# The order of eight projection tiles: one for all tokens and one for the own tokens in turns

**Profiler page.** One profiled execution on the slowest core, in us unless ns is written; L12 is line 12 of the kernel. 1 busy time (PEld: TensorE's weight loads), 2 busy tenths in 40 slices (PEclk: granted clock), 3 DMA queues, 4 the chain that ended last, 5 costly groups with the idle time before them and its releaser, 6 DMA issues.

```text
span 1277.4 us, 23093 instructions; the slowest of 8 cores (1264.5 to 1277.4 us)
## 1 busy us (share of the span) xinstructions
PE 1201.5 (94%) x9365; PEld 911.6 (71%) x9365; DVE 868.9 (68%) x1458; ACT 626.3 (49%) x808; POOL 3.1 (0%) x10
## 2 busy tenths in 40 slices
PE   5997989999999999999999889998999999998997
PEld 5997989899989999988887544444555555444544
DVE  5795334344265766665666678778999988777786
ACT  4501112114342433333334566657888877666665
POOL 0000000000000000000000000000000000000000
PEclk9999999999999999999999999999999999999999
DMA  8837545344187853544445899999999999999996
GB/s 266 280 117 222 158 135 168 95 138 144 50 279 220 258 154 119 193 143 137 155 161 184 273 324 329 319 327 309 329 330 335 331 324 336 340 326 330 332 337 229
DMA packets 105949, 304.51 MB, mean 238 GB/s; under 512 B 13134, under 2 KB 35182, under 8 KB 105330
## 3 DMA queue, kind: packets, MB, share of 16 engines
q1 hardware_dynamic: 84176, 277.61, 66.5%
q10 hardware_dynamic: 21668, 25.43, 6.7%
HBM read 293.67 MB, written 9.33 MB: 237 GB/s over the span
## 4 chain that ended last, share of the span: by engine, by line
PE 58%; DMA 24%; DVE 11%; ACT 3%; issue 2%; SPq 2%; ACTq 0%; DVEq 0%
PE gp L1930 14%; PE gp L2258 12%; DMA work<-in_w_down 11%; PE gp L2273 5%; DVE lo L411 5%; DMA raw<-in_w_in 5%; PE mp L1239 4%; PE gp L1222 4%; PE gp L1239 4%; PE mp L1222 3%; DMA raw<-in_w_up 3%; DMA raw<-in_w_down 3%; ACT hi L2157 2%; PE mp L1408 2%; DMA work<-in_w_q 2%
## 5 line engine op out<-in xcount | busy, mean ns | idle before, releaser
L411 DVE TENSOR_TENSOR lo<-work,hi 128x1024 fp32r<-128x1024 f32 x267 | 322.8, 1223 | 60.2 <-ACT hi L2157 55.3
L2157 ACT ACTIVATE hi<-raw 128x1024 fp32r<-128x1024 f32 x183 | 193.3, 1058 | 341.2 <-DMA raw<-in_w_in 103.1
L2157 ACT ACTIVATE hi<-work 128x1024 fp32r<-128x1024 f32 x267 | 279.8, 1059 | 99.3 <-DMA work<-in_w_down 37.6
L1930 PE MATMUL gp<-hi,own_parts 128*65 128x512 f32 x832 | 264.2, 399 | 12.8 <-DVE lo L411 7.6
L411 DVE TENSOR_TENSOR lo<-raw,hi 128x1024 fp32r<-128x1024 f32 x183 | 221.8, 1219 | 55.1 <-ACT hi L2157 53.8
L2258 PE MATMUL gp<-x_parts,hi 128*128 128x260 f32 x1088 | 200.3, 286 | 3.2 <-DVE lo L411 3.1
L1930 PE MATMUL gp<-hi,hidden_parts 128*65 128x512 f32 x512 | 162.1, 398 | 14.4 <-DVE lo L411 13.9
L1930 PEld LDWEIGHTS gp<-hi,own_parts 128*65 128x65 f32 x832 | 108.5, 137 | 93.5 <-issue 13.5
L2258 PEld LDWEIGHTS gp<-x_parts,hi 128*128 128x128 f32 x1088 | 168.9, 190 | 6.1 <-issue 3.5
L1930 PE MATMUL gp<-lo,own_parts 128*65 128x512 f32 x416 | 164.3, 395 | 0.0
L2258 PE MATMUL gp<-x_parts,lo 128*128 128x260 f32 x544 | 154.2, 283 | 0.0
(11 more groups left out here) (375 smaller groups left out, 1593.4 us busy)
## 6 DMA issues: line engine op xcount, KB each, us to landing
work<-in_w_up SPq DMA_DIRECT2D x96, 512.0 KB, 13.2
work<-in_w_down SPq DMA_DIRECT2D x96, 512.0 KB, 18.8
raw<-in_w_in SPq DMA_DIRECT2D x79, 512.0 KB, 5.0
raw<-in_w_v SPq DMA_DIRECT2D x32, 512.0 KB, 3.9
raw<-in_w_up SPq DMA_DIRECT2D x32, 512.0 KB, 13.8
raw<-in_w_down SPq DMA_DIRECT2D x32, 512.0 KB, 19.1
raw<-in_w_k SPq DMA_DIRECT2D x29, 512.0 KB, 4.6
work<-in_w_out SPq DMA_DIRECT2D x24, 512.0 KB, 8.0
```

The source lines that it names most:

```text
L411: nc.vector.tensor_tensor(shaped(lo[:, u % RING, :], u), raw_slot(u), shaped(hi[:, u % RING, :], u).bitcast(F32), ALU.subtract).then_inc(l ...
L1930: last = nc.tensor.matmul(bank, x[:, k, :], y[:, s, w], start=a, stop=b)
L2157: nc.scalar.activation(shaped(hi[:, u % RING, :], u), raw_slot(u), ACT.Copy).then_inc(hi_ready, 1)
```

**Old kernel.**

| what | before |
|---|---|
| time, median of 3 runs (us) | 1288.65 (1288.5 to 1295.56) |
| the profiled execution's own time (us) | 1279.16 |
| its span on the slowest core, core 5 (us) | 1277.4 |
| spans of the eight cores (us) | 1264.5 to 1277.4 |
| TensorE busy | 1201.5 us, 94% |
| VectorE busy | 868.9 us, 68% |
| ScalarE busy | 626.3 us, 49% |
| chain that ended last | PE 58%, DMA 24%, DVE 11%, ACT 3% |

**Task.**

```python
proj = h @ p['w_in']                       # 2048 x 6400
pa, pb, pc, pd = jnp.split(proj, [A_COLS, A_COLS + B_COLS, A_COLS + B_COLS + C_COLS], axis=-1)
...
# group C, RWKV-7: token shift, then receptance, key, value, ...
prev = jnp.concatenate([st_shift[:, None, :].astype(pc.dtype), pc[:, :-1]], axis=1)
xs = pc + (prev - pc) * p['mu_c']
r, kc, vc, wl, al, gl = jnp.split(xs, [...], axis=-1)
...
# group D, Conformer convolution: GLU, 31 taps, layernorm, swish
u_d = d1 * jax.nn.sigmoid(d2)
c = causal_dwconv(ud_ext, p['conv_d_w']) + p['conv_d_b']
c = layernorm_lastdim(c, EPS) * p['ln_d_g'].astype(f32) + p['ln_d_b'].astype(f32)
y_d = jax.nn.silu(c)
```

**Modification.** Tiles 8 to 15 were the four value tiles (channels 8 to 11 of group C, all tokens) followed by the four receptance tiles (0 to 3, own tokens). They now come in turns: value, receptance, value, receptance, and so on. The new list `R_ORDER` maps the place in the order to the old number, and the four places in the code that told values from receptance by that number go by it. The units of the other groups and the numbers at which their work is laid in between stay as they were.

```diff
 SLOTS = [D0 + GT * (1 - n % 2) + n // 2 for n in range(ND_T)]
-SLOTS += [C0 + n for n in (8, 9, 10, 11, 0, 1, 2, 3)]
+R_ORDER = (0, 4, 1, 5, 2, 6, 3, 7)
+SLOTS += [C0 + (8, 9, 10, 11, 0, 1, 2, 3)[m] for m in R_ORDER]
...
         def own_only(n):
 
-            return n < R_S or R_S + GT <= n < B_S or of_a(n) or n == K_S + 1 or (B_S <= n < K_S and (n - B_S) % 4 in (0, 3))
+            return n < R_S or R_S <= n < B_S and R_ORDER[n - R_S] >= GT or of_a(n) or n == K_S + 1 or (B_S <= n < K_S and (n - B_S) % 4 in (0, 3))
...
             V.tensor_copy(c_last[:, c, :], x[:, NP - 1:]).then_inc(S("c_diff"), 1)
-            t0 = LATE0 if 4 <= n < 8 or n == 9 else 0
+            m = R_ORDER[n] if n < 8 else n
+            t0 = LATE0 if 4 <= m < 8 or m == 9 else 0
...
             if n < 8:
                 dve.wait_ge(S("c_shifted"), n + 1)
-                V.tensor_copy(c_rv[:, 1 - n // GT, n % GT, :], x[:, NP:]).then_inc(S("c_rv"), 1)
+                V.tensor_copy(c_rv[:, 1 - m // GT, m % GT, :], x[:, NP:]).then_inc(S("c_rv"), 1)
...
                 act.wait_ge(S("c_shifted"), m + 1)
-                t0 = LATE0 if m >= 4 else 0
+                t0 = LATE0 if R_ORDER[m] >= GT else 0
                 act.dma_start(pt[:, SLOTS[R_S + m] - C0, t0:], stg[:, m % 2, t0:]).then_inc(S(f"stored{m % 2}"), 16)
```

**Predicted.** VectorE, not TensorE, was taken to set the pace where the change acts; new waits of 12.2 us against 7.8 us removed gave 4.4 us more, so 1293 us, 8 times in 10 between 1285 and 1300.

**Outcome.** The edit cost 0.59% of the run time.

The changed kernel took 1300.68 us (median) where the kernel before, run beside it, took 1290.34 us. The ratio over undisturbed runs is 1.0059, with a 95% interval of 1.0036 to 1.0082: slower by about 7.6 us (4.6 to 10.6).

The account below looks back on a forecast made before the run.

Parts of the forecast that it names:

- the new order brings TensorE to VectorE's results before they are made: Tiles 8 to 16: TensorE comes earlier to VectorE's results while the taps stay where they were; new waits of 12.2 us.
- Removed: Where the change acts: TensorE's 4.7 us of waits for weights and 3.1 us for low halves go away.
- First new wait, for the low half of the second full tile: After one own-token tile of 3.8 us, TensorE stands about 4.6 us until this low half ends, near 72.4 us.
- The next low half: The low half after the first one of the second full tile costs TensorE another 1.2 us.
- The wait for the convolution's sum: The sum ahead of the convolution's mean comes near 94 us, but TensorE would ask at 89: 4.9 us.
- The wait at the next stage's first full tile: Its load starts only when an own-token unit is used up, so it waits perhaps 1.5 us.
- the sum itself: Over the changed stretch: new waits of 12.2 us against 7.8 us removed, 4.4 us more.
- the claim that little behind the stretch would give the loss back: Behind the changed stretch TensorE was busy nearly all the time, so little there can give the 4.4 us back.
- The way to the other side: VectorE is freed sooner than reckoned, the 4.7 us of weight waits go, no new ones come: 1283 us.

**Why the prediction was right in its direction and short in its size.**

The forecast was slower by 4.4 us, to 1293 us. It came out slower by 7.6 us (4.6 to 10.6; ratio 1.0059, 1.0036 to 1.0082), so the forecast lies just under the interval. In the stretch from tile 8 to tile 17, where the change acts, the loss was 6.3 us on the mean of eight cores (72.6 to 78.9).

The main cause is the one forecast: the new order brings TensorE to VectorE's results before they are made. These are the low halves of the weights, which a tile for all tokens (a full tile) needs, and the convolution's sum. VectorE is full there (24.83 of 25.00 us), largely with the convolution's 124 taps, which the change left in their places. With 120 of the taps left out, the new order took 66.5 us for the stretch and the old one 70.9: the same reordering then gains 4.4 us there, though the whole times don't resolve it. With all the taps kept but spread over more units, the new order took 73.3 us instead of 78.9, while the same spread in the old order changed little (71.9 for 72.6).

Point by point:

- Removed, forecast 7.8 us (4.7 for weights, 3.1 for low halves). The waits for weights went on every core, as said. But 7.8 us was the slowest core's figure; the mean of eight cores was 6.4.
- First new wait, for the low half of the second full tile, forecast 4.6 us: 2.5 to 6.0, on average 4.7.
- The next low half, forecast 1.2 us: no wait was seen, because TensorE was working through that tile at a lower clock (13.6 us on average in place of 11.7). With the clock held up by idle matmuls, whose results nobody reads, 1 us of it appeared on five of eight cores.
- The wait for the convolution's sum, forecast 4.9 us: 3.4 to 4.8, on average 4.3.
- The wait at the next stage's first full tile, forecast 1.5 us: 0.7 to 1.9, on average 1.15. It is no new loss: the kernel before waited there for 1.7 us on average, and the forecast had that among the waits removed.

So waits grew by 10.2 - 6.4 = 3.8 us, near the 4.4 forecast. That it is so near is in part luck: the new waits were put 2.0 us too high (12.2 for 10.2) and the old ones 1.4 us (7.8 for 6.4). The step that failed is the sum itself. With new waits of 12.2 us against 7.8 us removed, 4.4 us more, it took a wait to cost its length and nothing behind it. Behind the wait for the convolution's sum the granted clock fell, on the slowest core to 0.50 for some 6 us; the full tile that followed (tile 12) took 13.5 us on average in place of 11.7. TensorE was busy for 2.5 us more with the same matmuls (68.7 us of the stretch, 66.2 before), a term that the forecast put at nothing. Waits (3.8) and this (2.5) make the 6.3 us. With the two waits filled by 28 idle matmuls each, tile 12 was back at 11.7 us on all cores and the stretch 2.1 us shorter, at 76.8 us. The 1.3 us between the stretch and the whole lie within the interval. Behind tile 17 the profiled executions of one order differ among themselves by 5 to 6 us, so whether a little more was lost there is open.

Nothing speaks against the claim that little behind the stretch would give the loss back: the whole kernel lost 7.6 us by the middle of its interval, no less than the stretch, though the interval's lower end (4.6) leaves room for some of it. The way to the other side, 1283 us, needed VectorE to be free sooner. With 120 of the taps left out, the stretch bore that out (66.5 us for 72.6 before); the whole time, at 0.9996 of the kernel before (0.9955 to 1.0036), did not show it. VectorE was not free sooner, and so the condition was missing.

**What to carry to other kernels.**

Work laid between the steps of another engine by number moves in time when those steps get another length. Before reordering, go through the list of the engine that is full (here VectorE) and ask when each result that TensorE waits for will be made in the new order, and count in what TensorE loses after standing still, not only while it does. Here the order that smooths the weight loads gained only with most of the helper's work left out (4.4 us in the stretch). Spreading the same work to match the new order got the stretch back to about the old time (73.3 us, 72.6 before), not below it; that a better spread would pay is not shown.

**What the runs showed of the hardware.**

A wait of a few microseconds on TensorE can cost more behind it than the trace's list of waits tells. After the 4.7 us for the convolution's sum, the granted clock was 0.50 and 0.53 in the next two windows of 3 us, and 1.00 only then. It did not fall every time: core 3 of the changed kernel waited 3.4 us at the same place, kept 1.00, and did tile 12 in 11.7 us. The length of the wait alone did not decide it: core 1 waited only 2.5 us ahead of tile 10, and there the next three windows of 2 us show 0.79, 0.50 and 0.86. And a slow clock can hide a wait: the second low half of tile 10 showed as a wait only where the clock stayed at 1.00. Matmuls that nobody reads, issued in a wait that exists anyway, gave 2.1 us back in the stretch; the whole time didn't show it.
